# First halves of twelve mixing tiles multiplied between the pieces of the first modulation, in a hybrid decoder step

### What is the reference?

```python
mod = (c @ w_ada + b_ada)[:, None, :]
sh1, sc1, gt1, sh2, sc2, gt2 = jnp.split(mod, 6, axis=-1)
h = rmsnorm(x, g_norm1) * (1 + sc1) + sh1
proj = h @ w_in
bg, cg, hc, p, u, v, gates = jnp.split(proj, cuts, axis=-1)
y_a, conv_state = conv_mixer(bg, cg, hc, conv_w, prev_conv)
y_b, pool_state = pool_mixer(p, prev_pool, pos0, pool_w, pool_scale)
y_c, v_rows = gmlp_mixer(u, v, g_v, w_s, b_s)
...
x = x + gt1 * (merged @ w_o)
h2 = rmsnorm(x, g_norm2) * (1 + sc2) + sh2
x = x + gt2 * hier_moe(h2, w_rg, b_rg, w_re, b_re, w_gate, w_up, w_down)
```

### What does the change do?

The first halves of mixing tiles 0 to 11 are multiplied on their own, ten of them between the last 16 pieces of w_ada (the groups 4 to 7) and two behind them. ScalarE stores each result in `partial`. When all of h is there, the twelve second halves are multiplied, and VectorE adds the two results into `proj`. The last 16 pieces of w_ada go through four buffers of their own; the ring slots that they had hold the twelve half tiles (two to a `mixw` buffer, 0.5 MB each), whose loads stand between the loads of the pieces. The loops of mixing tiles begin at tile 12.

```diff
--- before.py
+++ after.py
@@ -62,6 +62,8 @@
 MIX_RING = 6
 MIX_IT = MIX_TILES // MIX_RING
 MIX_HALVES = 2 * MIX_TILES
+FIRST = 12
+FIRST_IT = FIRST // MIX_RING
 GATE_HALVES = 9
 WO_BASE = MIX_HALVES + KT * GATE_HALVES
 WO_HALVES = 2 * KT
@@ -165,7 +167,8 @@
         mh, ml = region(o_h, o_y, ("mh", [P, KT, T], F32R), ("ml", [P, KT, T], F32R))
         proj, = region(o_y, o_p, ("proj", [P, MIX_TILES, T], F32))
         ysp, = region(o_y, o_p, ("ysp", [P, MIX_TILES, T], F32R))
-        xa, sq1 = region(o_y, o_p, ("xa", [P, KT, T], F32), ("sq1", [P, KT, T], F32))
+        xa, sq1, partial = region(o_y, o_p, ("xa", [P, KT, T], F32), ("sq1", [P, KT, T], F32), ("partial", [P, FIRST, T], F32))
+        adas = [at(f"adas{k}", o_y + KT * T * 4 + 8 * KB * k, [P, 4, 512]) for k in range(2)] + [ring8[6], ring8[7]]
         x1, = region(o_y, o_p, ("x1", [P, KT, T], F32))
         h2, = region(o_y + 2 * KT * T * 4, o_p, ("h2", [P, KT, T], F32))
 
@@ -223,6 +226,9 @@
             sem(n) for n in ("x_loaded", "c_loaded", "par_loaded", "mixpar_loaded", "x1_loaded"))
         slot_loaded = [sem(f"slot_loaded{k}") for k in range(12)]
         early_loaded = [sem("early_loaded0"), sem("early_loaded1")]
+        adas_loaded = [sem(f"adas_loaded{k}") for k in range(4)]
+        first_loaded = [sem(f"first_loaded{k}") for k in range(FIRST)]
+        first_saved = sem("first_saved")
         mix_loaded = [sem(f"mix_loaded{k}") for k in range(MIX_RING)]
         br_loaded = sem("br_loaded")
         ada_loaded = [sem("ada_loaded0"), sem("ada_loaded1")]
@@ -267,11 +273,15 @@
                              "hs_ready", "yp_ready"))
 
 
+        def first_unit(u):
+            h, t = u // FIRST, u % FIRST
+            return mixw[t // 2][:, HALF * (t % 2):HALF * (t % 2 + 1), :], first_loaded[t], 16 * (h + 1), u, u % NSPL
+
         def mix_unit(it, k):
             if k >= 2 * MIX_RING:
                 it, k = it + 1, k - 2 * MIX_RING
             s, h = k // 2, k % 2
-            return (mixw[s][:, HALF * h:HALF * (h + 1), :], mix_loaded[s], it * 16 + 16, it * (2 * MIX_RING) + k, k % NSPL)
+            return (mixw[s][:, HALF * h:HALF * (h + 1), :], mix_loaded[s], it * 16 + 16 * (1 - FIRST_IT), it * (2 * MIX_RING) + k, k % NSPL)
 
         def gate_unit(ot, k):
             if k >= GATE_HALVES:
@@ -279,14 +289,14 @@
             u = ot * GATE_HALVES + (MIX_HALVES + k)
             if k < 6:
                 return (mixw[k // 2][:, HALF * (k % 2):HALF * (k % 2 + 1), :], mix_loaded[k // 2],
-                        ot * 16 + 16 * (MIX_IT + 1), u, k % NSPL)
+                        ot * 16 + 16 * (MIX_IT + 1 - FIRST_IT), u, k % NSPL)
             return brw[:, HALF * (k - 6):HALF * (k - 5), :], br_loaded, ot * 16 + 16, u, k % NSPL
 
         def wo_unit(v, k):
             if k >= 6:
                 v, k = v + 1, k - 6
             s, h = k // 2, k % 2
-            return (mixw[s][:, HALF * h:HALF * (h + 1), :], mix_loaded[s], v * 16 + 16 * (MIX_IT + KT + 1),
+            return (mixw[s][:, HALF * h:HALF * (h + 1), :], mix_loaded[s], v * 16 + 16 * (MIX_IT + KT + 1 - FIRST_IT),
                     v * 6 + (WO_BASE + k), k % NSPL)
 
         def mix_then_gates(it, k):
@@ -300,7 +310,7 @@
 
         def slot_uses(k):
 
-            return 16 * (ADA1_BLOCKS // 2) if k < 8 else 0
+            return 32 if k < 8 else 0
 
         block = ctx.enter_context(nc.Block())
 
@@ -320,21 +330,47 @@
             for k in range(8):
                 sp.dma_start(ring8[k][:], ada_src(slice(4 * (k // 4), 4 * (k // 4) + 1), k % 4))\
                     .then_inc(slot_loaded[k], 16)
-            with sp.Fori(0, 3) as it:
-                for k in range(8):
-                    sp.wait_ge(ada_used, it * 8 + (k + 1))
-                    sp.dma_start(ring8[k][:], ada_src(ds(it + (1 + 4 * (k // 4)), 1), k % 4))\
-                        .then_inc(slot_loaded[k], 16)
-
-
-            for k in range(MIX_RING):
-                sp.wait_ge(ada_used, 24 + k + 1)
-                sp.dma_start(mixw[k][:], w_mix[k]).then_inc(mix_loaded[k], 16)
+            for k in range(8):
+                sp.wait_ge(ada_used, k + 1)
+                blk = 1 + 4 * (k // 4)
+                sp.dma_start(ring8[k][:], ada_src(slice(blk, blk + 1), k % 4)).then_inc(slot_loaded[k], 16)
+
+            def ada_late(n, j):
+                blk = n // 2 + 4 * (n % 2)
+                if n > 4:
+                    sp.wait_ge(ada_used, 4 * n + j - 3)
+                elif j < 2:
+                    sp.wait_ge(sums_done, 1)
+                else:
+                    sp.wait_ge(ada_used, 13 + j)
+                sp.dma_start(adas[j][:], ada_src(slice(blk, blk + 1), j)).then_inc(adas_loaded[j], 16)
+
+            def first_load(u):
+                src, loaded, _, _, _ = first_unit(u)
+                h, t = u // FIRST, u % FIRST
+                if h == 0:
+                    sp.wait_ge(ada_used, 8 + t // 2 + 1)
+                else:
+                    sp.wait_ge(lo_ready, t + 1)
+                sp.dma_start(src, w_mix[t, :, HALF * h:HALF * (h + 1), :]).then_inc(loaded, 16)
+
+            halves = iter(range(2 * FIRST))
+            for n, before in ((4, (0, 0, 2, 0)), (5, (1, 1, 1, 1)), (6, (1, 1, 1, 1)), (7, (1, 1, 0, 0))):
+                for j in range(4):
+                    for _ in range(before[j]):
+                        first_load(next(halves))
+                    ada_late(n, j)
+            for u in halves:
+                if u == FIRST + 6:
+                    break
+                first_load(u)
 
             sp.wait_ge(ada_used, 32)
             sp.dma_start(wst[:], w_s).then_inc(mixpar_loaded, 16)
             sp.dma_start(bs[:], b_s.partition_broadcast(P)).then_inc(mixpar_loaded, 16)
             sp.dma_start(zzs[:], conv_in).then_inc(mixpar_loaded, 16)
+            for u in range(FIRST + 6, 2 * FIRST):
+                first_load(u)
             sp.wait_ge(h_ready, 4)
             sp.wait_ge(hp_ready, 4)
             sp.dma_start(pw[:], pool_w).then_inc(mixpar_loaded, 16)
@@ -343,7 +379,7 @@
             for b in range(NB):
                 sp.dma_start(bd[NL * b:NL * b + NL, :, NL * b:NL * b + NL], w_s[0:NL, :, 0:NL])\
                     .then_inc(mixpar_loaded, 16)
-            with sp.Fori(1, MIX_IT) as it:
+            with sp.Fori(FIRST_IT, MIX_IT) as it:
                 for k in range(MIX_RING):
                     sp.wait_ge(lo_ready, it * 12 + (2 * k + 2 - 12))
                     sp.dma_start(mixw[k][:], w_mix[ds(it * MIX_RING + k, 1)].rearrange("a p k c -> p (a k) c"))\
@@ -649,14 +685,45 @@
             for q in range(4):
                 act.activation(sq1[:, 4 * q:4 * q + 4, :], xa[:, 4 * q:4 * q + 4, :], ACT.Square).then_inc(sq_ready, 1)
             root(1)
-            for q in range(4):
-                save_part(2 * q)
-                save_part(2 * q + 1)
+
+            def h_heads(q):
                 modulate(xa, a1, SH1, q, q + 1)
                 act.wait_ge(hp_ready, q + 1)
                 act.activation(hh[:, 4 * q:4 * q + 4, :], xa[:, 4 * q:4 * q + 4, :], ACT.Copy).then_inc(hh_ready, 1)
-            for k in range(NSPL):
-                split_hi(mix_unit(0, k))
+
+            def first_of(u):
+                return first_unit(u) if u < 2 * FIRST else mix_unit(FIRST_IT, u - 2 * FIRST)
+
+            def save_first(t):
+                act.wait_ge(w_used, t + 1 + NSPL)
+                act.activation(partial[:, t, :], bank[t % MIX_RING][:, 0:T], ACT.Copy).then_inc(first_saved, 1)
+                split_hi(first_of(t + NSPL))
+
+            for q in range(2):
+                save_part(2 * q)
+                save_part(2 * q + 1)
+                h_heads(q)
+            for u in range(NSPL):
+                split_hi(first_unit(u))
+            save_first(0)
+            save_part(4)
+            for t in range(1, 5):
+                save_first(t)
+            save_part(5)
+            save_first(5)
+            h_heads(2)
+            save_first(6)
+            save_first(7)
+            save_part(6)
+            save_first(8)
+            save_part(7)
+            save_first(9)
+            h_heads(3)
+            save_first(10)
+            save_first(11)
+            for u in range(FIRST, 2 * FIRST):
+                split_hi(first_of(u + NSPL))
+            act.wait_ge(tile_saved, MIX_RING + FIRST)
 
 
             def mix_step(it, s, unit):
@@ -666,7 +733,7 @@
                                bank[s][:, 0:T], ACT.Copy).then_inc(tile_saved, 1)
                 split_hi(unit(it, 2 * s + 4))
 
-            with act.Fori(0, MIX_IT - 1) as it:
+            with act.Fori(FIRST_IT, MIX_IT - 1) as it:
                 for s in range(MIX_RING):
                     mix_step(it, s, mix_unit)
 
@@ -868,8 +935,8 @@
             rsqrt(bank[0][:, 0:T], D, 1)
             chain.link(tt(xa[:], xa[:], v_rs[:].unsqueeze(1).broadcast_to([P, KT, T]), ALU.mult))
             dve.wait_ge(par_loaded, 48)
-            for q in range(4):
```

(61 more changed lines are left out.)

### What did one profiled run look like?

One profiled execution on the slowest core, in us unless ns is written; L12 is line 12 of the kernel. 1 busy time (PEld: TensorE's weight loads), 2 busy tenths in 40 slices (PEclk: granted clock), 3 DMA queues, 4 the chain that ended last, 5 costly groups with the idle time before them and its releaser, 6 DMA issues.

```text
span 1614.0 us, 25973 instructions
## 1 busy us (share of the span) xinstructions
PE 1518.1 (94%) x10284; PEld 1181.9 (73%) x10284; DVE 572.3 (35%) x844; ACT 472.4 (29%) x586; POOL 230.5 (14%) x390
## 2 busy tenths in 40 slices
PE   6779999999999999999999999998999989989984
PEld 3259999999989989899899899996544434434432
DVE  2134444433543334433344335544132222222224
ACT  2223333334333443433434434432101101101102
POOL 0006677810510000000000001220000000000002
PEclk9779999999999999999999999999999999999997
DMA  9994455443167766567665677544999999999991
GB/s 379 422 394 169 163 169 180 159 166 122 43 274 279 292 265 270 221 273 291 266 275 221 270 292 305 204 161 159 359 422 421 422 420 422 422 421 422 422 417 64
DMA packets 63115, 456.67 MB, mean 283 GB/s; under 512 B 7728, under 2 KB 8112, under 8 KB 9440
## 3 DMA queue, kind: packets, MB, share of 16 engines
q1 hardware_dynamic: 62352, 454.66, 70.7%
q0 software_dynamic: 720, 1.41, 0.3%
HBM read 452.93 MB, written 3.12 MB: 283 GB/s over the span
## 4 chain that ended last, share of the span: by engine, by line
PE 81%; DMA 14%; DVE 2%; ACT 1%; issue 1%; SPq 1%; DVEq 0%; ACTq 0%
PE bank_g L1242 14%; PE bank_g L1244 14%; PE bank_g L1243 14%; PE bank_g L1517 9%; PE bank_y L1551 5%; DMA ring<-in_w_ada 5%; DMA dring<-in_w_down 5%; PE bank_y L1242 4%; PE bank_y L1243 4%; PE bank_y L1244 4%; DMA ring<-in_w_up 4%; PE bank_y L1213 4%; PE bank_g L1460 1%; PE bank_y L1222 1%; DVE x L1097 1%
## 5 line engine op out<-in xcount | busy, mean ns | idle before, releaser
L817 DVE TENSOR_TENSOR wl<-mixw,wh 128x1024 fp32r<-128x1024 f32 x224 | 285.0, 1275 | 445.0 <-ACT wh L629 438.5
L1242 PE MATMUL bank_g<-hh,wh 128*128 128x288 f32 x1280 | 383.0, 299 | 6.7 <-DVE wl L817 6.7
L1243 PE MATMUL bank_g<-hl,wh 128*128 128x288 f32 x1280 | 379.2, 296 | 0.0
L1244 PE MATMUL bank_g<-hh,wl 128*128 128x288 f32 x1280 | 377.8, 295 | 0.0
L629 ACT ACTIVATE wh<-mixw 128x1024 fp32r<-128x1024 f32 x224 | 236.4, 1058 | 302.7 <-PE bank_g L1244 188.7
L1242 PEld LDWEIGHTS bank_g<-hh,wh 128*128 128x128 f32 x1280 | 241.6, 189 | 20.4 <-issue 13.4
L1244 PEld LDWEIGHTS bank_g<-hh,wl 128*128 128x128 f32 x1280 | 242.6, 190 | 0.0
L1517 PE MATMUL bank_g<-ring,xg 128*64 128x512 f32 x1008 | 225.6, 595 | 18.1 <-DMA ring<-in_w_up 11.4
L1243 PEld LDWEIGHTS bank_g<-hl,wh 128*128 128x128 f32 x1280 | 241.9, 189 | 0.1
L1517 PEld LDWEIGHTS bank_g<-ring,xg 128*64 128x64 f32 x1008 | 77.2, 137 | 147.1 <-issue 145.7
L1551 PE MATMUL bank_y<-dring,hidT 128*64 128x512 f32 x512 | 112.3, 594 | 12.6 <-DVE x L817 9.3
(11 more groups left out here) (284 smaller groups left out, 2100.1 us busy)
## 6 DMA issues: line engine op xcount, KB each, us to landing
adaw<-in_w_ada SPq DMA_DIRECT2D x64, 1024.0 KB, 6.4
ring<-in_w_up SPq DMA_DIRECT2D x64, 1024.0 KB, 20.8
dring<-in_w_down SPq DMA_DIRECT2D x64, 1024.0 KB, 21.0
ring<-in_w_gate SPq DMA_DIRECT2D x62, 1024.0 KB, 19.3
mixw<-in_w_mix SPq DMA_DIRECT2D x48, 1024.0 KB, 4.9
mixw<-in_w_gt SPq DMA_DIRECT2D x48, 1024.0 KB, 8.5
ring<-in_w_ada SPq DMA_DIRECT2D x32, 1024.0 KB, 17.7
brw<-in_w_br SPq DMA_DIRECT2D x16, 1536.0 KB, 9.4
```

Of the source, the lines that this page charges most:

```text
L817: return dve.tensor_tensor(out, a, b, op)
L1242: mm(out, wh[:, s, k, :], hi[:, first + k, :], start=start and k == 0, stop=False)
L1243: mm(out, wh[:, s, k, :], lo[:, first + k, :], start=False, stop=False)
L1244: last = mm(out, wl[:, s, k, :], hi[:, first + k, :], start=False, stop=stop and k == HALF - 1)
```

### How fast was the old version?

| | |
|---|---|
| median of 3 runs | 1615.03 us (1611.13 to 1615.72) |
| profiled execution | 1615.81 us, span 1614.0 us |
| TensorE busy | 1518.1 us, 94% of the span |
| VectorE, ScalarE, GpSimd busy | 572.3, 472.4, 230.5 us |
| bytes moved | 456.67 MB, mean 283 GB/s |
| chain that ended last | PE 81%, DMA 14% |

### What happened to the run time?

The edit saved 1.2% of the run time.

| | before | changed |
|---|---|---|
| median | 1613.91 us (1611.13 to 1615.72, 4 runs) | 1593.91 us (1589.02 to 1595.99, 4 runs) |
| span of the profiled execution | 1614.0 us | 1587.2 us |

The ratio is 0.9878, 95% interval 0.986 to 0.9896: faster by 20 us. The profiled execution of the changed kernel is its fastest one.

A forecast was written before the change was run, and what follows sets the result against it. Before, full DMA engines loading w_ada bound the stage; afterwards TensorE's 60 us would, not the loads. A gain of at most 18.6 us, less 4 us, gave 1615.0 - 14.6, about 1600.4 us, range 1594 to 1609 us.

The forecast's parts named there:

- What bounds the stage: Up to 93 us the kernel waits for w_ada: DMA engines full at 421 GB/s, TensorE busy 12.01 of 20 us.
- The start of the first half: First of the twelve halves starts near 64.6 us, after hl's second quarter at 63.3 us and one split of weights.
- TensorE's sum of 60 us: From about 64.6 us: 12 halves (41 us), 14 pieces (15 us), four selections (4 us), to about 125 us.
- the clock of the first half: The first half's 24 products run at 1.2 GHz and take 5.8 us instead of 3.2 us, 2.6 us too much.
- The loads hardly bound it: While w_ada streams, 6 MB more take 15 us; last piece near 108 us if no buffer is waited for.
- The last quarter of h under the last two halves: At the end of the stretch, the last quarter of hl falls under the last two first halves.
- The deduction of 4 us: Taken off the gain for pieces landing late behind their four buffers and for hand-overs between engines.
- largest gain of 18.6 us: At 125 us, 41 us of mixing are done instead of 22.4 us, so the gain is at most 18.6 us.
- The way to end slower: Halves hold up w_ada reloads, TensorE idles some 9 us at 1.2 GHz, other 11 halves cost 29 us more: 1634 us; slower 0.05.
- The add on VectorE: Adding the two half results costs nothing, with VectorE busy 8.79 of 20 us.

### Why was the prediction right?

**The main cause.** In the kernel before, the last 13 pieces of w_ada, four selections and the norm's serial end filled the 39.2 us from 63.4 us to the first mixing product at 102.6 us, and from 55 us on TensorE was idle for 17.7 us, at a granted clock of 0.81 and then 0.70. Now twelve halves of mixing tiles are multiplied in that stretch: they take about 41 of the 59.9 us from 63.4 to 123.3 us, and 14 pieces, four selections and two short waits only the other 19. With the same loads, but all twelve products moved behind w_ada, the kernel took 1622.8 us; with the products between the pieces, 1593.6 us. These 29.2 us are the worth of the products between the pieces. A large part of them pays for the loads: 6 MB between the pieces put the last piece at 108.9 us instead of 93.1 us, and without the products the kernel was 11.1 us slower than the kernel before.

**What bounds the stage: right.** The prediction read the stage as bound by DMA with TensorE half used. The DMA engines moved 421 GB/s at 80 to 100 us before and still 396 GB/s after, and TensorE went from 12.01 to 20.00 us busy of 20. The Trainium skill, "DMA: Bandwidth & Descriptors", section "Bandwidth", puts the ceiling of the fabric at 435 GB/s; the trace agrees, as the stream never passed 424 GB/s in a window of 20 us in any profile here.

**The start of the first half: right.** It was put at 64.6 us, when two quarters of h and one split are there; it was 63.4 us, and 65.1 us in a second profile of the changed kernel.

**TensorE's sum of 60 us: right.** Twelve halves, 14 pieces and four selections took from 63.4 to 122.4 us, 59.1 us, and from 65.1 to 126.4 us, 61.3 us, in the second profile. Of the 2.2 us between them, 1.1 us are a longer wait for the last piece and 1.1 us the clock of the first half, which took 4.8 us in the one (the clock rose after 3 us) and 5.9 us in the other (5.8 us were forecast). The Trainium skill, "TensorE: Matmul & The Clock Gate", Part 1, says that the number of slow matmuls at the start of a kernel varies from run to run. Here, 63 us into the kernel, these two executions agree: 12 of the 24 products ran at 1.2 GHz in one and 22 in the other.

**The loads hardly bound it: right, but their time was too early.** The last piece was expected near 108 us if no buffer is waited for; TensorE had it at 110.7 us in the first profile and at 114.7 us in the second. A buffer was waited for: its load set out only when TensorE had finished with a piece, at 103.2 us and at 106.0 us. Most of the delay was covered by products, and TensorE waited 0.7 us and 1.8 us, its only waits for w_ada from the first half on.

**The last quarter of h under the last two halves: right but for 0.84 us.** In the timeline VectorE splits one more half of weights (1.22 us) before it turns to the last modulation, and TensorE waits 0.84 us for it, in both profiles; another order was not tried.

**The deduction of 4 us: the term that was too large.** It was taken off a largest gain of 18.6 us for pieces that land late and for hand-overs. Measured were 0.7 + 0.84 = 1.5 us in one profile and 1.8 + 0.84 = 2.6 us in the other, and in the first profile more than that was made good by an earlier start (63.4 us) and an earlier rise of the clock. That was luck: the second profile of the same kernel had neither. The start of the second halves then gives 12 x 3.2 + 2.6 - (123.3 - 102.6) = 20.3 us in the first pair of profiles and 41.0 - (127.3 - 102.9) = 16.6 us in the second, whose two profiles were taken on different chips; timed were 20.0 us and, in a second series, 18.9 us. The forecast of 14.6 us was the right way and too small, and 1593.9 us stands at the very edge of the range, 1594 to 1609 us (0.1 us under it before rounding).

**The way to end slower did not come.** The prediction named it: the halves hold up the reloads of w_ada, TensorE idles between the pieces and stays at 1.2 GHz, 1634 us. The granted clock was 1.00 from 80 to 120 us. Parts of it showed where products were fewer. With six halves, each behind one piece of w_ada, the stream fell to 267 GB/s and the clock to 0.62 at 100 to 120 us, and the second halves began 15.9 us after the old start of mixing; still 8.1 us were gained. With the loads between the pieces and no products there, the clock was 0.50 from 60 to 100 us.

**What the cut in halves is worth without the interleaving:** with all loads and products of the halves behind w_ada the kernel took 1605.0 us, 7.9 us (5.0 to 10.8) less than before. So loads and products between the pieces together are worth 1605.0 - 1593.6 = 11.4 us over that kernel, and this is the net gain of the interleaving; the rest of the 18.9 us came without it. Its profile shows the products starting only 2.8 to 3.1 us sooner; where the other 5 us come from, and whether they are more than the scatter of executions, stays open. Six halves between the pieces gave 8.1 us, and 8.5 us when spread over more pieces, hardly more than none between them, so that the gain grows with each half is not shown; in those kernels TensorE had nothing to multiply during the last quarter's modulation. The add on VectorE was not tested alone. TensorE was busy 20.00 of 20 us while the adds ran at 140 to 160 us, so no wait of it is seen.

### What carries over to other kernels?

Where a stream of weights bounds a stage and TensorE idles at a low clock, look for later products whose inputs are already complete, and count both sides: each half tile cost 1.3 us of the stream (15.8 us for twelve, the move from eight buffers to four included) and took 3.2 us of TensorE off the stage behind. The loads without the products were a loss of 11 us, so where the loads go between the pieces the products must go there too. Look at three things: whether a piece and its products take longer than the loads beside them (267 GB/s instead of 411 GB/s where they did, though the time did not settle what that costs), whether products are left to cover the serial end of the stage, and what the plain form brings, with everything behind the stream, which here gave 7.9 of 18.9 us.

### What did the runs show that was not expected?

Two profiles of the kernel before differ by 3.4 us in one stage, because the granted clock at 425 to 445 us was 0.83 in one and 1.00 in the other; the same four small products there took 1.15 us or 0.64 us. They differ by another 3.2 us behind the first sigmoid, where the change touches nothing. A gain read from one pair of profiles (26.8 us here) must be held against the timed ratio (18.9 and 20.0 us).
